# Order of high-weight and low-weight matmuls within a unit of weights

### What does this kernel compute?

```python
proj = h @ w_in                                   # rglru_layer: 2048 -> 4096
return (jax.nn.gelu(gate_br) * y) @ w_out         # 2048 -> 2048
...
u = causal_depthwise_conv(h @ w_up, conv_w, conv_b)   # conv_ffn: 2048 -> 11264
val, gate = jnp.split(u, 2, axis=-1)
return (jax.nn.gelu(gate) * val) @ w_down             # 5632 -> 2048
```

### Which lines change?

The four k of a unit are taken two at a time. For two k the four matmuls with high weights come first, and then the four with low weights. Number, shapes, operands and banks of the matmuls are the same; the wait before the unit and the release after its last matmul stay where they were. Where a unit is worked on in two parts of two k each, the second pair of the loop is empty.

```diff
             pe.wait_ge(lo_done, times(c + 1, i, per))
-            for k in ks:
-                xk = k0 + k - ks[0]
-                if ready:
-                    ready(xk)
-                both = x[:, xk, :, :].rearrange("p a n -> p (a n)")
-                for m in range(2):
-                    w = slice((2 * k + m) * P, (2 * k + m + 1) * P)
-                    nc.tensor.matmul(ps[:, bank + m, :], w_hi[:, s, w], both, start=start and k == ks[0],
-                                     stop=False, skip_group_check=True)
-                for m in range(2):
-                    w = slice((2 * k + m) * P, (2 * k + m + 1) * P)
-                    last = nc.tensor.matmul(ps[:, bank + m, SEQ:2 * SEQ], w_lo[:, s, w], x[:, xk, 0, :], start=False,
-                                            stop=stop and k == ks[-1], skip_group_check=True)
+            for two in (ks[0:2], ks[2:4]):
+                for k in two:
+                    xk = k0 + k - ks[0]
+                    if ready:
+                        ready(xk)
+                    both = x[:, xk, :, :].rearrange("p a n -> p (a n)")
+                    for m in range(2):
+                        w = slice((2 * k + m) * P, (2 * k + m + 1) * P)
+                        nc.tensor.matmul(ps[:, bank + m, :], w_hi[:, s, w], both, start=start and k == ks[0],
+                                         stop=False, skip_group_check=True)
+                for k in two:
+                    xk = k0 + k - ks[0]
+                    for m in range(2):
+                        w = slice((2 * k + m) * P, (2 * k + m + 1) * P)
+                        last = nc.tensor.matmul(ps[:, bank + m, SEQ:2 * SEQ], w_lo[:, s, w], x[:, xk, 0, :], start=False,
+                                                stop=stop and k == ks[-1], skip_group_check=True)
             if done:
                 last.then_inc(pe_unit, 1)
```

### What did one profiled run look like?

One profiled execution on the slowest core, in us unless ns is written; L12 is line 12 of the kernel. 1 busy time (PEld: TensorE's weight loads), 2 busy tenths in 40 slices (PEclk: granted clock), 3 DMA queues, 4 the chain that ended last, 5 costly groups with the idle time before them and its releaser, 6 DMA issues.

```text
span 2345.0 us, 38374 instructions
## 1 busy us (share of the span) xinstructions
PE 2302.9 (98%) x13036; PEld 1997.7 (85%) x13036; DVE 1588.4 (68%) x1968; ACT 1238.7 (53%) x1692; POOL 221.7 (9%) x207
## 2 busy tenths in 40 slices
PE   7999999999999999999999999999999999999999
PEld 6888878978888888888888888887888888888888
DVE  7766776576777777765555778667777777774444
ACT  5554555465555555544444776555555555553332
POOL 6630001130000000000000100212000000000000
PEclk9999999999999999999999999999999999999999
DMA  7565435545555555565555555534555555556554
GB/s 277 175 199 197 135 106 178 180 132 163 193 185 183 188 200 181 180 210 189 189 187 186 180 189 187 181 138 149 202 184 179 194 191 188 183 189 201 189 188 160
DMA packets 118077, 426.92 MB, mean 182 GB/s; under 512 B 13504, under 2 KB 14144, under 8 KB 117872
## 3 DMA queue, kind: packets, MB, share of 16 engines
q1 hardware_dynamic: 116640, 418.36, 53.5%
q0 software_dynamic: 1360, 7.52, 0.9%
HBM read 423.73 MB, written 2.10 MB: 182 GB/s over the span
## 4 chain that ended last, share of the span: by engine, by line
PE 89%; POOL 4%; issue 3%; DVE 2%; ACT 1%; DMA 1%; POOLq 0%; SPq 0%; ACTq 0%; DVEq 0%
PE ps L332 50%; PE ps L336 25%; PE ps L352 9%; PE ps L317 1%; POOL acc L405 1%; POOL sq L404 1%; PE ps L592 1%; PE ps L758 1%; POOL acc L1703 0%; DVE w_lo L307 0%; DMA memT<-in_mem_t 0%; POOL acc L1704 0%; PE ps L577 0%; ACT w_hi L301 0%; POOL rq L1644 0%
## 5 line engine op out<-in xcount | busy, mean ns | idle before, releaser
L307 DVE TENSOR_TENSOR w_lo<-raw,w_hi 128x1024 fp32r<-128x1024 f32 x788 | 963.8, 1244 | 514.1 <-ACT w_hi L301 510.8
L301 ACT ACTIVATE w_hi<-raw 128x1024 fp32r<-128x1024 f32 x788 | 811.9, 1054 | 593.1 <-PE ps L336 437.7
L332 PE MATMUL ps<-xg_hl,w_hi 128*128 128x512 f32 x3328 | 1047.8, 396 | 5.4 <-DVE w_lo L307 4.5
L336 PEld LDWEIGHTS ps<-xg_hl,w_lo 128*128 128x128 f32 x3328 | 625.9, 188 | 148.0
L336 PE MATMUL ps<-xg_hl,w_lo 128*128 128x256 f32 x3328 | 654.6, 278 | 0.0
L332 PE MATMUL ps<-a_hl,w_hi 128*128 128x512 f32 x2048 | 644.9, 396 | 8.3 <-DVE xT L1388 4.7
L332 PEld LDWEIGHTS ps<-xg_hl,w_hi 128*128 128x128 f32 x3328 | 507.6, 189 | 6.3 <-issue 4.8
L336 PEld LDWEIGHTS ps<-a_hl,w_lo 128*128 128x128 f32 x2048 | 384.7, 188 | 91.0
L336 PE MATMUL ps<-a_hl,w_lo 128*128 128x256 f32 x2048 | 402.4, 278 | 0.0
L332 PEld LDWEIGHTS ps<-a_hl,w_hi 128*128 128x128 f32 x2048 | 311.8, 189 | 11.2 <-DVE xT L1388 7.2
L1040 ACT ACTIVATE y_buf<-u_buf,fconv 128x256 f32<-128x256 f32 x176 | 96.4, 595 | 228.0 <-DVE u_buf L1470 228.0
(11 more groups left out here) (186 smaller groups left out, 1414.8 us busy)
## 6 DMA issues: line engine op xcount, KB each, us to landing
raw<-in_w_stream SPq DMA_DIRECT2D x788, 512.0 KB, 3.9
bias<-in_rel_bias POOLq DMA_DIRECT2D x4, 768.0 KB, 6.0
memT<-in_mem_t POOLq DMA_DIRECT2D x1, 2048.0 KB, 11.0
gate_w<-in_gate_w POOLq DMA_DIRECT2D x4, 512.0 KB, 3.8
out_t<-xT SPq DMA_DIRECT2D x8, 256.0 KB, 4.4
xT<-in_x_t SPq DMA_DIRECT2D x2, 512.0 KB, 8.7
xT<-in_x_t SPq DMA_DIRECT2D x2, 384.0 KB, 6.0
xT<-in_x_t SPq DMA_DIRECT2D x1, 256.0 KB, 4.0
```

Of the source, the lines that this page charges most:

```text
L301: nc.scalar.activation(w_hi[:, s, :], raw[:, s, :], ACT.Copy).then_inc(hi_done, 1)
L307: nc.vector.tensor_tensor(w_lo[:, s, :], raw[:, s, :], w_hi[:, s, :].bitcast(F), ALU.subtract).then_inc(lo_done, 1)
L332: nc.tensor.matmul(ps[:, bank + m, :], w_hi[:, s, w], both, start=start and k == ks[0], stop=False, skip_group_check=True)
L336: last = nc.tensor.matmul(ps[:, bank + m, SEQ:2 * SEQ], w_lo[:, s, w], x[:, xk, 0, :], start=False, stop=stop and k == ks[-1], skip_group_ ...
```

### What were the times without the change?

| what | value |
|---|---|
| median of 3 runs | 2347.33 us (2344.61 to 2349.43) |
| the profiled execution: its time | 2346.71 us |
| the profiled execution: span of the trace | 2345.0 us |
| PE (TensorE matmul) busy | 2302.9 us, 98% of the span |
| PEld (TensorE weight load) busy | 1997.7 us, 85% |
| DVE (VectorE) busy | 1588.4 us, 68% |
| ACT (ScalarE) busy | 1238.7 us, 53% |
| mean granted TensorE clock | 0.998 of full speed |

### Faster or slower?

Run time went up by 0.59%.

The changed kernel takes 2361.39 us (median of 5 runs, 2359.44 to 2361.53) beside 2346.41 us for the kernel before (5 runs, 2344.61 to 2349.43): the ratio is 1.0059, with a 95% interval of 1.0046 to 1.0073. It is slower by 15.0 us. The profiled execution has a span of 2359.8 us, 14.8 us more than before.

What follows compares the result with a forecast made beforehand. The prediction took TensorE alone, through the pace of its matmuls, to bound the kernel where the change acts. From 2347.3 us it took off about 1 us for fewer switches, giving 2346 us, range 2335 to 2353 us.

Steps and rivals of the forecast that it cites:

- TensorE alone sets the time here: Lines 332 and 336, 75% of the chain of waits: only the pace of the matmuls can move the time.
- The step that failed: Feed-forward matmuls: long ones 227 ns as in attention projections, short ones 120, 13 ns fixed part each, nothing for a switch.
- The count: Feed-forward layer, 100 us window: 576 matmuls, read as 694 ns for one k of two long and two short.
- 0 to 1 ns gained per k: High- and low-weight matmuls: estimated gain from halving the switches, over 2688 k, 0 to 3 us.
- The prediction's other guess: Short matmuls under 120 ns, a switch carrying 4 ns: 2688 fewer switches save about 11 us; faster by over 0.2%, chance 0.26.
- The route to slower that the prediction named: Four shorts in a row cannot hide weight loads: 2688 x 5 ns = 13 us, 2361 us; slower by over 0.2%, chance 0.13.

### Why was the prediction wrong?

The main cause of the slowdown: in the new order TensorE starts its matmuls in a slower repeating pattern, 2807 ns for a unit of 16 matmuls (eight long ones of 512 columns, eight short ones of 256) where the old order has 2787 ns, everywhere in the changed products. Over 672 units this is 13.4 us of the 15.0 us. No wait, transfer or clock is part of that pace: PE is busy for all of a hundred microseconds at the full granted clock in both kernels, and its idle time in front of these matmuls went from 13.7 to 13.3 us. Another 1.5 us in the profiled execution is clock: at about 1650 us it fell to half behind a wait, where the kernel before kept it in full behind the same wait.

That TensorE alone sets the time here, and that the pace of its matmuls is what the order can move, was right.

The step that failed is the one that carried the pace of the 512-column matmuls over from the attention projections ("if that holds for the long ones here too") and concluded that each matmul pays a fixed part of its own, with nothing left for a switch between the kinds. It did not hold. There a stream of equal matmuls runs at 227 ns each. Here, in the kernel before, the long ones stand 233 ns from the next start and the short ones 115, not 227 and 120. The two errors nearly cancel in the sum of one k (two long, two short), which hid that the mixture has a pace of its own. The count misled too: 576 matmuls in a window of 100 us gave 694 ns for one k, but the count includes records that merely reach into the window; 574 start in it. From the starts it is 2787 / 4 = 697 ns. Steady streams of both kinds would make 8 x 226.7 + 8 x 120.0 = 2774 ns a unit, so the old order stood 13 ns above that sum and the new one 33. The estimate of "0 to 1 ns gained per k" should have been 5 ns lost.

Where it was lost: the eight shorts of a unit went from 922 to 948 ns, and the eight longs only from 1865 to 1858. The prediction's other guess, that shorts below 120 ns would mean a price on the switch and so a gain, had the pace of the shorts right and the conclusion wrong. In twos the shorts had come faster (115 ns) than in an endless row (120); in fours they came at 117 to 120.

The route to slower that the prediction named (5 ns for each short beyond the second in a row, 2361 us) hit the time, and it rightly looked at the shorts, but that was luck: the first two shorts of a row became slower as well (117.5 and 119.6 ns instead of 115), and the price is no rule. With all eight longs of a unit first and all eight shorts after, six shorts of a unit stand beyond the second, which by that price is 6 x 5 x 672 = 20 us; the kernel lost 5.4 us. With two k mixed but the shorts kept in twos none stands beyond the second, and 8.2 us were lost all the same. Four other simple prices fell as well. A fixed gain for each run of shorts would have made long and short in strict turn 30 us faster; it was 10.9 us slower. A price for mixing two k would have put the twos with mixed k and the all-longs-first order at 15 us, not 8.2 and 5.4. A wait for the same PSUM columns would have shown when the two shorts of each pair changed places, so that one adds at once to what the long one before it wrote; that changed nothing (2346.11 against 2346.1 us). A price for changing the PSUM bank would have shown there too.

What the runs do show is a repeating pattern with a memory. First, with long and short in strict turn, one order had two paces: 2773 ns a unit in the second layer's up-projection and 2827 ns on average in most of the first layer's, from the same function and with the same shapes, each kept for hundreds of microseconds. Within the first layer's up-projection a single start that came 58 ns late turned the quicker pace into the slower one for more than 600 us, so the pace depends on what went before and not on the order alone. Second, the size of the short matmuls' weights takes part in it. With 64 instead of 128 weight columns in them (loads of 134 instead of 189 ns, and half the output rows) and the order and the streamed columns kept, the new order came down to 2773 ns a unit, which is the sum of the two steady paces above, and took 2337.0 us, while the old order rose to 2813 ns and took 2365.3 us. The sign of the difference between the two orders turned over. One fixed price per matmul, per switch or per run, the same in all kernels, cannot do that. A weight load that meets the matmul stream at a bad moment, again and again in a pattern that repeats, could; no run shows it.

The Trainium skill, page "TensorE: Matmul & The Clock Gate", section "Back-to-back issue gap", says that in a stream of weight loads and matmuls the spacing is set by both, pipelined. The trace agrees as far as it goes: smaller weight loads, and with them fewer output rows, moved the pace by -33 and by +27 ns a unit with the streamed columns unchanged. The same section has about 131 ns for 512 columns in such a stream; here it is 227 ns in the steady state, and the measurement decides.

What stays open: what inside TensorE makes the pattern, and why the old order stands closer to the sum of the steady paces than the new one. The share of the load itself is argued and not separated from that of the output rows.

### What carries over to other kernels?

When TensorE is busy without a pause and matmuls of different length are mixed, their order is a parameter to be measured and not one to be reasoned out: six arrangements of the same work (the two orders, and the four other ones) had medians between 2346 and 2361 us, and one of them had two paces. Read the pace from starts far apart in one loop, and not from the count in a window or from another stage with matmuls of one length. A gain or loss of this kind belongs to the size of the weights that a matmul loads as much as to an order (with half the columns in the short ones the better of the two orders became the worse), so it has to be measured again after any change to either.

### What did the runs show of the hardware that was not expected?

Timeline of PE, kernel after, in the attention projections, where all matmuls in a row have one length: first 512 columns, then 256.

```profile
184.66 0.63 PE L355 MATMUL ps<-w_hi,xg_hl 128*128 128x512 f32 x2
...
191.49 0.62 PE L355 MATMUL ps<-w_hi,xg_hl 128*128 128x512 f32 x2
...
109.42 0.40 PE L355 MATMUL ps<-w_hi,xg_hl 128*128 128x256 f32 x2
...
111.22 0.40 PE L355 MATMUL ps<-w_hi,xg_hl 128*128 128x256 f32 x2
```

From 184.66 to 191.49 stand 30 matmuls (228 ns each) and from 109.42 to 111.22 fifteen (120 ns each), in the untouched part of the kernel. The same 227 and 120 ns appear at the end of the long runs of eight when all highs come first. So equal matmuls have a steady pace here that mixing disturbs: a change from short to long took five long matmuls to die away there (233.3, 235.8, 228.3, 232.5, 230.8, then 226.7 ns).

Matmuls with fewer weight columns can make a kernel slower: with the low-weight loads cut from 189 to 134 ns, and half the output rows, the order of the kernel before lost 18.7 us. And the disturbed pace can lock in: strict alternation repeated a pattern of six matmuls at 1060 ns for more than 600 us, where six at its other pace take 1040 ns.

The paces do not lie just anywhere. From 180 units in a row of each trace a unit takes 2773.33 ns (the new order with half loads), 2786.66 (the order before, also with its low pair reversed), 2793.33 (all high first), 2799.99 (twos with mixed k), 2806.66 (the new order) and 2813.33 (the order before with half loads), and the two paces of strict alternation make 2773.33 and 2826.67. Each lies a whole number of steps of 6.67 ns above 2773.33. No run shows where the step comes from.
